# Two encoder layers on eight cores: stages joined, activations held transposed on chip, and filler work put among the attention steps

**Profiler page.** How to read it: one execution, slowest core, us unless ns; L and a number is a source line. 1 busy time by engine, 2 the same in 40 slices (tenths; PEclk the granted TensorE clock), 3 DMA queues, 4 the chain that set the end, 5 groups by cost and what they waited for, 6 DMA issues and landing times.

```text
span 4439.8 us, 59900 instructions; the slowest of 8 cores (4420.7 to 4439.8 us)
## 1 busy us (share of the span) xinstructions
PE 4088.3 (92%) x20170; PEld 1898.1 (43%) x20170; DVE 1257.0 (28%) x1910; ACT 2026.3 (46%) x3121; POOL 822.0 (19%) x497
## 2 busy tenths in 40 slices
PE   7997979999999996779999899979978699998998
PEld 4554534444444433434444345434434344443443
DVE  1113431222222215511111133223356111221333
ACT  3333339999999995711111134444447211111111
POOL 1000000000000004611100044434456111000443
PEclk9998989999999998889999999989989799999999
DMA  8753430111111006764444256522157744332464
GB/s 222 214 164 117 120 104 9 40 40 40 49 40 40 6 1 207 250 143 76 76 86 77 81 169 194 171 80 64 42 176 263 170 76 76 67 58 66 148 191 147
DMA packets 396635, 484.47 MB, mean 109 GB/s; under 512 B 106553, under 2 KB 313401, under 8 KB 393626
## 3 DMA queue, kind: packets, MB, share of 16 engines
q1 hardware_dynamic: 292722, 433.45, 31.3%
q0 software_dynamic: 103616, 47.20, 8.9%
HBM read 341.78 MB, written 186.58 MB: 119 GB/s over the span
## 4 chain that ended last, share of the span: by engine, by line
PE 80%; DMA 8%; DVE 3%; ACT 3%; issue 2%; SPq 2%; POOL 2%; DVEq 0%; ACTq 0%; POOLq 0%
PE bpair L196 77%; DMA arena<-aT_s 3%; PE bpair L371 2%; ACT arena L774 2%; DMA arena<-xT_s 1%; SPq L833 1%; DMA arena<-xown 1%; POOL arena L359 1%; POOL arena L360 1%; DVE arena L798 1%; DMA arena<-x_s 1%; PE bpair L768 1%; DVE arena L723 1%; DMA arena<-mixT_s 1%; DVE arena L343 0%
## 5 line engine op out<-in xcount | busy, mean ns | idle before, releaser
L196 PE MATMUL bpair<-arena 128*128 128x512 bf16 (+7 forms) x18626 | 3917.1, 367 | 273.8 <-DMA arena<-ffn_w 65.2
L196 PEld LDWEIGHTS bpair<-arena 128*128 128x128 bf16 (+3 forms) x18626 | 1720.7, 98 | 2430.8 <-issue 668.8
L704 ACT ACTIVATE arena<-bpair 128x1024 bf16<-128x1024 f32 (+3 forms) x1152 | 986.0, 1052 | 60.5 <-PE bpair L196 59.1
L359 POOL TENSOR_TENSOR arena<-arena 128x1024 f32<-128x1024 f32 (+1 forms) x142 | 347.6, 2448 | 1930.5 <-issue 1284.5
L863 ACT ACTIVATE arena<-bpair 128x512 bf16<-128x512 f32 x352 | 210.2, 597 | 1013.6 <-PE bpair L196 1013.6
L864 DVE TENSOR_TENSOR arena<-bpair,arena 128x512 bf16<-128x512 f32 x352 | 243.4, 692 | 1061.6 <-PE bpair L196 1061.6
L723 DVE RECIPROCAL arena<-bpair 64x512 f32<-64x512 f32 x64 | 215.1, 3361 | 780.5 <-PE bpair L196 780.3
L360 POOL TENSOR_TENSOR arena<-arena 128x1024 f32<-128x1024 f32 (+1 forms) x142 | 326.8, 2301 | 20.7 <-POOL arena L359 0.6
L798 DVE SCALAR_TENSOR_TENSOR arena<-arena,bpair 128x512 f32<-128x512 f32 x256 | 175.7, 686 | 491.2 <-PE bpair L196 380.7
L774 ACT ACTIVATE arena<-bpair,arena 128x128 bf16<-128x128 f32 x768 | 276.1, 472 | 0.0
L346 ACT ACTIVATE arena<-arena 128x1 f32<-128x1 f32 x160 | 48.1, 301 | 495.7 <-DVE arena L345 462.0
(11 more groups left out here) (69 smaller groups left out, 722.6 us busy)
## 6 DMA issues: line engine op xcount, KB each, us to landing
aT_s<-arena SPq DMA_DIRECT2D x176, 256.0 KB, 2.8
arena<-aT_s SPq DMA_DIRECT2D x32, 1408.0 KB, 10.4
arena<-ffn_w POOLq DMA_DIRECT2D x132, 256.0 KB, 7.1
arena<-xfull SPq DMA_DIRECT2D x64, 512.0 KB, 9.8
arena<-xown SPq DMA_DIRECT2D x16, 2048.0 KB, 15.4
x_s<-arena SPq DMA_DIRECT2D x16, 2048.0 KB, 7.9
arena<-x_s SPq DMA_DIRECT2D x32, 1024.0 KB, 12.8
arena<-xT_s SPq DMA_DIRECT2D x24, 1024.0 KB, 16.3
```

Of the source, the lines that this page charges most:

```text
L196: return lambda e: e.matmul(out, lhsT=lhsT, rhs=rhs, start=start, stop=stop)
L359: S.add(gb_eng, lambda e: e.tensor_tensor(out=o, in0=z, in1=g_t, op=ALU.mult), reads=[zkey, gkey], writes=[okey])
L704: S.add('act', lambda e, bp=bp, c0=c0, idx=idx: e.activation(out=pT[idx % 3][:, :, c0:512], in_=bp[:, :].rearrange("p (u t) -> p u t", u=2 ...
```

**Starting point.**

- timed runs: 4842.26 and 4968.36 us, median 4905.31 us
- profiled execution: 4441.3 us; span of its slowest core 4439.8 us
- TensorE matmul (PE): 4088.3 us busy, 92%; granted clock 0.958 on that core
- ScalarE (ACT): 2026.3 us, 46%
- VectorE (DVE): 1257.0 us, 28%
- GpSimd (POOL): 822.0 us, 19%
- transfers: 109 GB/s mean

**Reference program.**

```python
def fox_conv_mixer(x, w_in, b_f, conv_w, w_out):            # layer 0
    proj = x @ w_in                                          # (B,S,3080)
    q, k, v, f_logit, b_gate, c_gate, h = jnp.split(proj, cuts, axis=-1)
    log_f = jax.nn.log_sigmoid((f_logit + b_f).astype(jnp.float32))
    # 8 heads x 64: softmax(q.k/8 + c[t] - c[s]) v, causal, c = cumsum(log_f)
    attn = forgetting_attention(q.reshape(heads), k.reshape(heads), v.reshape(heads), log_f)
    conv = short_conv_mixer(h, b_gate, c_gate, conv_w)       # 512 channels, width 3
    return jnp.concatenate([attn.astype(x.dtype), conv], axis=-1) @ w_out

def gmlp_mixer(x, w_in, v_ln_g, v_ln_b, w_s, b_s, w_out):   # layer 1
    u, v = jnp.split(jax.nn.gelu(x @ w_in, approximate=False), 2, axis=-1)
    v = layer_norm(v, v_ln_g, v_ln_b)
    s = jnp.einsum('gij,bcjgd->bcigd', w, vb) + b_s.T[None, None, :, :, None]
    return (u * s.reshape(bsz, s_len, GMLP_WIDTH)) @ w_out

for layer in range(2):
    x = layer_norm(ALPHA * x + m, mix_ln_g[layer], mix_ln_b[layer])
    x = layer_norm(ALPHA * x + swiglu(x, ffn_w_in[layer], ffn_w_out[layer]),
                   ffn_ln_g[layer], ffn_ln_b[layer])         # hidden width 2816
```

**Patch.** The host hands x over already transposed, once for the core's own blocks and once for the other core's, and the loads cast it to bf16. The transposed activations of all 4096 own positions stay on chip from stage to stage: each LayerNorm's bf16 result is turned by TensorE into the place where the layer's input lay. The row form (fp32) for the residual still goes through HBM. The barriers are gone; an instruction waits for what it reads or overwrites, and a tile that is laid over older ones waits for their readers. The loop over heads becomes a loop over query tiles with all heads inside, with keys and values loaded in segments of 1024. The last convolution tile and the first output projection with its LayerNorm are put between attention steps, two matmuls at a time by a count of credits; for them two of the eight PSUM banks are set aside, and the scores use two pairs of banks instead of three. LayerNorm takes its root on GpSimd by a power, the square root on ScalarE is gone. In the gMLP the bias of the spatial product is one 512-column matmul for a half block instead of eight narrow ones.

```diff
-    def barrier(self):
...
-        S.barrier()
...
+    def claim(self, key, deps):
+
+        t = self.tiles[key[1]]
+        t.keys.add(key)
+        for o in self.tiles:
+            if o is t or o.hi <= t.lo or o.lo >= t.hi or not o.keys:
+                continue
+            o.dead = True
...
+        XO = xt_tiles('xo')
+        X1 = xt_tiles('x1T')
+        X2 = xt_tiles('x2T')
+        X3 = xt_tiles('x3T')
...
+        def x_load(dst, src, t, dk):
+            S.add('pool', lambda e: e.dma_start(out=dst.b3(8, 512), in_=src[:, t * 512:(t + 1) * 512].rearrange("(k p) t -> p k t", p=128)),
+                  writes=[dst.k()], dkey=dk)
...
-        def transposes_to_bf16(src_blk, src_keys, dstT, dst_key_fn, nblk, evac='act', extra_f32=None):
-            for kc in range(KC):
-                bk, bkk = nb()
-                S.add('pe', [lambda e, b=b, kc=kc, bk=bk: e.transpose(out=bk[:, b * 128:(b + 1) * 128],
-                                                                      in_=src_blk(b)[:, kc * 128:(kc + 1) * 128],
-                                                                      identity=identf) for b in range(nblk)],
-                      reads=list(src_keys) + ['identf'], writes=[bkk])
...
+        NCONV = 5
         for t in range(8):
+            half_tile(t, 0)
+            q_tile(t)
...
+                x_load(XO[t + 2], xTown, t + 2, ('xo', t + 2))
+                x_load(xth[(t + 2) % 3], xToth, t + 2, ('xth', (t + 2) % 3))
+            if t == 3:
+                halo()
+            if t >= 3:
+                run(conv(t - 3, 8))
+
...
+            ln_ctr[0] += 1
+            stt, mv, ve, rs, nbt = sc['st'], sc['mv'], sc['ve'], sc['rs'], sc['nb']
+            S.add('dve', [lambda e: e.bn_stats(out=stt.f[:, 0:6], in_=z[:, 0:512]),
+                          lambda e: e.bn_stats(out=stt.f[:, 6:12], in_=z[:, 512:1024])], reads=[zk], writes=[stt.k()])
+            S.add('dve', lambda e: e.bn_aggr(out=mv.f[:, 0:2], in_=stt.f[:, 0:12]), reads=[stt.k()], writes=[mv.k()])
+            S.add('dve', lambda e: e.tensor_scalar(out=ve.f[:, 0:1], in0=mv.f[:, 1:2], scalar1=EPS, scalar2=None, op0=ALU.add), reads=[mv.k()], writes=[ve.k()])
+            S.add('pool', lambda e: e.tensor_tensor(out=rs.f[:, 0:1], in0=ve.f[:, 0:1], in1=mhalf.f[:, 0:1], op=ALU.pow), reads=[ve.k(), mhalf.k()], writes=[rs.k()])
...
+            def half(self, g, hf, bk, bkk):
+                z = self.Z[g % len(self.Z)]
+                S.add('dve', lambda e: e.scalar_tensor_tensor(out=z.f[:, hf * 512:(hf + 1) * 512], in0=z.f[:, hf * 512:(hf + 1) * 512], scalar=ALPHA, in1=bk,
+                                                              op0=ALU.mult, op1=ALU.add), reads=[bkk, z.k()], writes=[z.k()])
+
+            def post(self, g, gain_eng=None):
+                z = self.Z[g % len(self.Z)]
+                ge = gain_eng or self.gain_eng
+                layer_norm_head(z.f, z.k())
+                tt(ge, z.f, z.k(), z.f, z.k(), self.gb[0].f, self.gb[0].k(), ALU.mult)
+                tt('pool', z.f, z.k(), z.f, z.k(), self.gb[1].f, self.gb[1].k(), ALU.add)
+                self.stores.append(g)
+                if self.XTd is not None:
+                    xb = self.xb[g % len(self.xb)]
...
+            def transpose(self):
+                g = self.pend.pop(0)
+                t, b = g // 4, g % 4
+                xb = self.xb[g % len(self.xb)]
+                bk, bkk = nb()
+                bb = bk.bitcast(BF16)
+                S.add('pe', [lambda e, c=c: e.transpose(out=bb[:, c * 128:(c + 1) * 128], in_=xb.b[:, c * 128:(c + 1) * 128], identity=identb.b) for c in range(8)],
+                      reads=[xb.k(), identb.k()], writes=[bkk])
+                dst = self.XTd[t]
+                src = bb.rearrange("p (c t) -> p c t", c=8)
+                if self.ev == 'act':
...
+            ln1.load()
+            yield 0
+            wk = [w.k() for w in Wo0]
+            for t in range(8):
+                while att['done'] < t:
+                    yield None
+                S.add('sp', lambda e, t=t: e.dma_start(out=mixt[0].b3(8, 512), in_=mixT_s[:, t * 512:(t + 1) * 512].rearrange("(c p) t -> p c t", p=128)),
+                      reads=[('mixa', t), ('mixc', t)], writes=[mixt[0].k()], dkey='mixt')
+                m3 = mixt[0].b3(8, 512)
+                yield 0
+                for b in range(4):
+                    g = 4 * t + b
+                    ln1.store()
+                    ln1.load()
+                    for hf in range(2):
+                        bk, bkk = nb()
+                        for c0 in range(0, 8, 2):
+                            S.add('pe', [mm(bk, m3[:, c, b * 128:(b + 1) * 128], Wo0[c].b[:, hf * 512:(hf + 1) * 512], c == 0, c == 7) for c in (c0, c0 + 1)],
+                                  reads=[mixt[0].k()] + wk, writes=[bkk])
+                            yield 2
+                        ln1.half(g, hf, bk, bkk)
...
+        g5 = conv(NCONV, 8)
+        for _ in range(6):
+            next(g5)
+        gates_a()
+        run(g5)
+        gates_b()
+        load_q(0)
+        for n in range(4):
+            load_seg(n)
+        run(conv(NCONV + 1, 4))
+
+        def filler():
+            yield from conv(NCONV + 2, 2)
+            yield from out_proj0()
+
+        rot['set'] = [6, 7]
+        fil = filler()
...
+                c0 = i * 128 if diag else 0
+                bp = bpairs[idx % 2]
...
+            while credit >= 2.0 and not fdone:
+                r = next(fil, 'end')
+                if r == 'end':
+                    fdone = True
+                elif r is None:
+                    credit = min(credit, 8.0)
+                    break
+                else:
+                    credit -= r
+        while not fdone:
+            if next(fil, 'end') == 'end':
+                fdone = True
...
+        def g_v(t):
+            x3 = X2[t].b3(8, 512)
+            for b in range(4):
+                v = vs[b % 2]
...
-                    fns = []
+                    fns = [mm(bk, onesb.b, bsp.b[:, hf * 512:(hf + 1) * 512], True, False)]
                     for q in range(4):
                         g = hf * 4 + q
-                        o_ = bk[:, q * 128:(q + 1) * 128]
-                        fns.append(mm(o_, vln[vi][:, g * 128:(g + 1) * 128], wsT[:, g, :], True, False))
-                        fns.append(mm(o_, onesb[0:1, 0:128], bshi[0:1, g * 128:(g + 1) * 128], False, False))
-                        fns.append(mm(o_, onesb[0:1, 0:128], bslo[0:1, g * 128:(g + 1) * 128], False, True))
-                    S.add('pe', fns, reads=[('vln', vi), 'wsT', 'onesb', 'bshi', 'bslo'], writes=[bkk])
...
+        for t in range(9):
+            if t < 8:
+                g_v(t)
+            if t >= 1:
+                g_out(t - 1)
+            if t < 8:
+                g_u(t)
+                g_spatial(t)
...
+        m.update({"xTown": np.ascontiguousarray(own.T), "xToth": np.ascontiguousarray(other.T), "xown": own,
+                  "xhaloT": np.ascontiguousarray(halo.reshape(64, D).T), "maskd": np.ascontiguousarray(mask), "ordd": ordm})
...
```

More of the change, by code:

```diff
@@ L68, in add @@
             op.dval = self.dma_cum[dkey]
[L69 to L74, removed]
+        deps = {}
+        for k in list(reads) + list(writes):
+            if k[0] == 'T':
+                t = self.tiles[k[1]]
+                assert not t.dead, (t.name, k)
+        for k in reads:
+            assert k in self.last_writer, k
+            w = self.last_writer[k]
+            deps[id(w)] = w
         for k in writes:
+            if k[0] == 'T' and k not in self.tiles[k[1]].keys:
+                self.claim(k, deps)
             w = self.last_writer.get(k)
@@ L176, in _, with build @@
             run_engine('sp', eng)
[L178 to L193, removed]
-def mm(out, lhsT, rhs, start, stop):
-    return lambda e: e.matmul(out, lhsT=lhsT, rhs=rhs, start=start, stop=stop)
-def build(debug=False, stop_after=99):
+def mm(out, lhsT, rhs, start, stop):
+    return lambda e: e.matmul(out, lhsT=lhsT, rhs=rhs, start=start, stop=stop, skip_group_check=True)
+AW = 52992
+XT0 = 1280
+R0 = XT0 + 16384
+RW = AW - R0
+def build():
     nc = bass.Bass("TRN2", target_bir_lowering=False)
@@ L287, in build @@
[L287 to L336, removed]
@@ new lines, in build, with xt_tiles @@
+        C = Area(0, XT0)
+        identb = C.t(64, 'identb')
+        maskb = C.t(128, 'maskb')
+        cw = C.t(12, 'cw')
+        bft = C.t(1, 'bft')
+        mhalf = C.t(1, 'mhalf')
+        onesb = C.t(64, 'onesb')
+        lnscr = [dict(st=C.t(12, 'st'), mv=C.t(2, 'mv'), ve=C.t(1, 've'), rs=C.t(1, 'rs'), nb=C.t(1, 'nb')) for _ in range(8)]
+        Wf = C.t(32, 'Wf')
+        xhT = C.t(256, 'xhT')
+        zhalo = C.t(256, 'zhalo')
+        ln_ctr = [0]
+        def xt_tiles(name):
+            return [Tile(S, arena, XT0 + t * 2048, XT0 + (t + 1) * 2048, f"{name}{t}") for t in range(8)]
@@ new lines, in build @@
+        lowP = A.off
```

(160 more changed lines are left out.)

1123 lines of the change are left out of this document (462 added, 661 removed).

**Outcome.** Slower: a run takes 4.6% more time than it did.

The kernel after the change takes 4673.93 us, the median of eleven runs (4668.21 to 5013.38); the kernel before takes 4486.81 us, the median of ten runs timed beside it. The ratio is 1.046, with a 95% interval of 1.042 to 1.051: the change made the kernel slower. The ratio isn't that of the two medians, since it leaves out executions in which the cores of one die or of both ran at a lower clock; the first two times of before (4842 and 4968 us) were such, which is why they lie above the profiled 4441.3 us.

A forecast was written before the change was run, and what follows sets the result against it. TensorE was taken to bound the kernel: 3810 us busy at the raised clock plus 140 us idle gave 3950 us against 4441.3 profiled, 0.89. Carried onto 4905 us, this gave 4365 us, range 3880 to 4560.

The forecast's parts named there:

- a quarter: TensorE's transposes: bf16 ones at an estimated quarter of the fp32 time, 50 us in all, saving 150 us.
- 3880: TensorE's busy time over the whole kernel, after savings on transposes (150 us) and bias matmuls (60 us).
- a rise of the clock: TensorE's granted clock: fewer pauses lift it from 0.958 to about 0.975, making 3880 us of busy time 3810.
- the idle time: TensorE's idle 351.5 us falls to 140: 25 start, 35 x loads and gate chain, 20 attention's ends, 60 gMLP.
- 20 us at the ends of attention: Attention's share of the 140 us of TensorE idle time expected to stay.
- 60 us in the gMLP: The gMLP's share of the 140 us of idle expected to stay, because its LayerNorm buffers are few.
- The case named for slower: Attention: two score buffers make exponentials and matmuls alternate, 1152 steps of 2.0 us, kernel about 5700 us; chance of slower 0.03.
- The base: Timed median of before, 4905 us, 10% above its profiled execution; the ratio 0.89 was carried onto it, giving 4365 us.

**Why the prediction was wrong.**

The kernel became 4.6% slower, where 11% faster was forecast, because two engines, TensorE in attention and VectorE in the LayerNorms, were given their work in an order in which an instruction that waits stands ahead of one that could run. With these two orders changed and nothing else, the profiled span fell from 4668.1 to 4287.8 us; it was 4439.8 before.

What was taken away came out about as forecast. The fp32 transposes of 200.3 us became bf16 transposes of 63.7 us; the forecast had 50, a quarter, which no row of before shows. The projections ahead of attention became 139 us shorter, though 14 to 28 us of that is a convolution tile that only moved (with it put back ahead of attention, attention began 14 us later in one pair of runs and 28 in another). TensorE's busy time fell only from 4088.3 to 4014.4 us. The forecast was 3880, or 3810 with a rise of the clock that didn't come; with VectorE's order changed alone it was 3955.5 us, and the rest of the miss wasn't taken apart.

The step that failed is the idle time: the prediction let 140 us of it stay of 352, and 654 us were measured. It allowed 20 us at the ends of attention and nothing within, and 1468 - 1216 = 252 us were measured there; it allowed 60 us in the gMLP, and 690 - 470 = 220 were measured.

**Attention, +292 us together with the output projection that moved into it.** The prediction took the length of an attention step from the kernel before (about 0.9 us, both engines nearly full) and let the filler, the convolution tile and the output projection put between the steps, lengthen it. It didn't read the order inside a step. Before, the scores of a step were issued first and the product with the values behind them; after, the product with the values comes first. It waits for the exponential of two steps back, and the scores, behind it in TensorE's queue, start only after its two matmuls; so ScalarE idled 0.3 to 0.4 us after each pair of exponentials and a step took 1.17 us, where it had taken 0.92. Without any filler, attention took 1342 us with the values first, even with the third pair of score banks put back, and 1100 us with the scores first and only two pairs, with TensorE's busy time and clock nearly the same. The order is thus worth 242 us of the 322 by which the 1342 us exceed the 1020 us of before; the other 80, among them whatever the missing pair costs, weren't taken apart. With the filler in place putting the scores first alone gave 128 us, because the filler had been using the gaps: it lengthened attention by 126 us with the values first (1342 to 1468) and by 229 us with the scores first (1100 to 1329).

**The case named for slower.** The prediction said that two score buffers instead of three would make exponentials and matmuls take turns, 2.0 us a step. Turns were taken, at 1.17 us a step, but not for that reason: with the values first two steps took 2.35 us with two pairs and with three, and with the scores first two pairs gave a step of 0.96 us.

**The gMLP, +124 us.** The prediction expected 60 us of idle there, from few LayerNorm buffers; 220 us were measured. The cause is on VectorE: the new cast to bf16 waits for GpSimd's two passes and stands ahead of the next block's evictions, so one block of the output projection costs its whole LayerNorm chain, 11.5 us, 6.46 of them VectorE idle, where its matmuls need about 3.5. Issuing the casts, and the last addition of the LayerNorm of the gMLP's v half, one block later took 167 us off the gMLP, 50 off the first SwiGLU, and 240 off the kernel, which made it 0.65% faster than the kernel before (0.2 to 1.1%). The Trainium skill, page "PSUM — Partial Sum Buffer", section "Engine vs sequencer instructions", says that the queues of ScalarE, VectorE and GpSimd are strictly first in, first out, and that matmuls start and complete in program order. The trace agrees: in the gMLP TensorE waited 6.56 us for an eviction that stood on VectorE behind a v addition, which itself waited 3.92 us for GpSimd.

**Both together.** With both orders changed the profiled span is 4287.8 us against 4439.8 before, and the timed ratio is 0.966 (0.951 to 0.982). So the change holds a gain, but not the forecast 11%: the filler's own loads still stopped attention for 75 us, of which a later use of the loaded tile gave 54 back, and with that too TensorE still stood idle for 4283.2 - 3955.0 = 328 us, where 140 had been forecast. Attention and the rest of the output projection then took 1340 us together, still 77 more than before.

**The clock.** A rise to 0.975 was forecast; 0.95 was granted. In the gMLP, with its pauses, it was 0.84 (0.90 before); with the casts later and the scores first it was 0.93 there, and 0.964 over the whole. These are means between the clock's two levels, 1.2 and 2.4 GHz, and the low ones are those of the stretches with pauses.

**The base.** The prediction carried its ratio onto 4905 us, the median of the first two runs of the kernel before; over ten runs it is 4486.81. That hid part of the error: a ratio of 0.89 of that would have been about 3990 us, against 4674 measured.

**What to carry to other kernels.**

Before busy times are added up, the order in which each in-order engine gets its work in the new loop should be written out: an instruction that waits for the slowest chain belongs behind all that doesn't. In attention this is scores ahead of the product with the values; in a LayerNorm tail it is the next block's eviction ahead of the last pass over the block before. And work slipped between steps needs its data on chip before its first matmul is issued.

**What the runs showed of the hardware.**

With three score pairs and the scores first an exponential of 128 x 1024 took 1.125 us on average, but a new one began every 0.92 us: neighbours overlap on ScalarE. With two pairs they were shorter, median 1.02 us, but began 0.96 us apart (13 in 12.49 us).
